# Adding the shift of two modulated channel norms on ScalarE instead of GpSimd

**Profile.** The page is one execution under the profiler, slowest core; times in us unless marked ns, Lnnn a source line. Parts: engine busy times, 40 slices in busy tenths (PEclk is TensorE's granted clock), DMA queues, the critical chain, the costliest instruction groups (busy, mean ns, idle before and its releaser), DMA issues. The chain is left out here.

```text
span 5765.7 us, 68405 instructions
## 1 busy us (share of the span) xinstructions
PE 4935.8 (86%) x27225; PEld 2643.7 (46%) x27225; DVE 1748.0 (30%) x3126; ACT 1313.8 (23%) x2082; POOL 608.5 (11%) x475
## 2 busy tenths in 40 slices
PE   6688888897989778999989768777888886999898
PEld 2254654542544533444434325566646642444344
DVE  5433243203620611111100035544515611111222
ACT  2222122102420620222200112323313411222200
POOL 0020120100010010000000022122300001000121
PEclk9898888898999889999999979888999998999999
DMA  3501101111021121111133111110010001111111
GB/s 76 81 19 29 36 7 34 34 30 26 1 71 51 34 84 33 37 40 36 33 107 95 61 34 44 43 44 16 29 41 1 1 27 29 40 36 40 40 31 60
DMA packets 302359, 232.26 MB, mean 40 GB/s; under 512 B 31155, under 2 KB 267366, under 8 KB 302054
## 3 DMA queue, kind: packets, MB, share of 16 engines
q1 hardware_dynamic: 302090, 228.40, 14.1%
HBM read 203.69 MB, written 24.67 MB: 40 GB/s over the span
## 5 line engine op out<-in xcount | busy, mean ns | idle before, releaser
L779 PE MATMUL psum<-ffn_in,up_slots 128*128 128x512 f32 x2816 | 1212.9, 594 | 54.3 <-DMA up_slots<-in_w_up_dram 35.7
L779 PEld LDWEIGHTS psum<-ffn_in,up_slots 128*128 128x128 f32 x2816 | 537.0, 191 | 730.3 <-issue 730.3
L816 DVE SCALAR_TENSOR_TENSOR conv<-u,conv_cols_a,conv 128x1024 f32<-128x1024 f32 x88 | 113.0, 1284 | 983.4 <-ACT conv L798 983.4
L2403 PE MATMUL psum<-hidden,w_slots 128*128 128x512 f32 x704 | 306.2, 597 | 9.6 <-DMA w_slots<-in_ffn_w_down_dram 9.6
L795 ACT ACTIVATE u<-psum 128x512 f32<-128x512 f32 x176 | 105.1, 597 | 892.8 <-PE psum L779 892.8
L2929 PE MATMUL psum<-h,w_slots 128*128 128x512 f32 (+1 forms) x576 | 218.6, 540 | 38.7 <-issue 36.5
L830 POOL TENSOR_TENSOR hidden<-conv 128x1024 f32 x44 | 103.1, 2344 | 1317.4 <-DVE conv L820 1317.4
L2403 PEld LDWEIGHTS psum<-hidden,w_slots 128*128 128x128 f32 x704 | 134.1, 191 | 176.4 <-issue 166.5
L1687 PE MATMUL psum<-x,w_slots 128*128 128x512 f32 x384 | 175.0, 619 | 34.5 <-issue 24.2
L2929 PEld LDWEIGHTS psum<-h,w_slots 128*128 128x128 f32 x576 | 112.5, 197 | 142.2 <-issue 137.3
L1687 PEld LDWEIGHTS psum<-x,w_slots 128*128 128x128 f32 x384 | 76.3, 200 | 133.2 <-issue 133.2
(11 more groups left out here) (575 smaller groups left out, 7821.0 us busy)
## 6 DMA issues: line engine op xcount, KB each, us to landing
mod_slots<-in_w_mod_dram SPq DMA_DIRECT2D x12, 2048.0 KB, 8.0
up_slots<-in_ffn_w_up_dram SPq DMA_DIRECT2D x44, 512.0 KB, 3.8
up_slots<-in_w_up_dram SPq DMA_DIRECT2D x44, 512.0 KB, 3.8
w_slots<-in_w_in_dram SPq DMA_DIRECT2D x38, 512.0 KB, 5.2
w_slots<-in_ffn_w_down_dram SPq DMA_DIRECT2D x8, 1408.0 KB, 12.4
rows_in<-in_x_dram SPq DMA_DIRECT2D x16, 512.0 KB, 3.6
gate_w<-in_w_in_dram SPq DMA_DIRECT2D x16, 512.0 KB, 6.0
gate_store<-gate_out SPq DMA_DIRECT2D x32, 256.0 KB, 2.6
```

Of the source, the lines that this page charges most:

```text
L779: last = nc.tensor.matmul(T.ps[b][:, :], slots[:, q, k, :], h[:, k, j * HALF:(j + 1) * HALF], start=(k == 0), stop=(k == KD - 1))
L816: nc.vector.scalar_tensor_tensor(out=conv[:, q, :], in0=u[:, q, first:first + S], scalar=conv_w[first][:, bass.ds(col, 1)], in1=conv[:, q, :],
L2403: last = nc.tensor.matmul(T.ps[bank][:, :], slots[:, b % 2, k, :], rhs[:, k, j * HALF:(j + 1) * HALF], start=(k == 0), stop=(k == KF - 1))
```

**Timings so far.**

| what | value |
|---|---|
| median of 3 runs | 5772.0 us (5768.3 to 5777.33) |
| the profiled execution, its time and its span | 5767.44 us, 5765.7 us |
| TensorE busy | 4935.8 us (86%) |
| TensorE weight loads busy | 2643.7 us (46%) |
| VectorE busy | 1748.0 us (30%) |
| ScalarE busy | 1313.8 us (23%) |
| GpSimd busy | 608.5 us (11%) |
| mean granted TensorE clock | 0.922 |

**Reference program.**

```python
def rms_norm(x, g):
    xf = x.astype(jnp.float32)
    y = xf * lax.rsqrt(jnp.mean(xf * xf, axis=-1, keepdims=True) + EPS)
    return (y * g.astype(jnp.float32)).astype(x.dtype)

def modulate(x, g, shift, scale):
    return rms_norm(x, g) * (1.0 + scale) + shift

def second_block(x, c, ctx, c_ctx, ...):
    ...
        h = modulate(x, norm1_g[l], sh1, sc1)
        hc = modulate(xc, norm1_g[l], cmod[0], cmod[1])
        lat_out, ctx_out = hybrid_mixer(h, hc, ...)
        x = x + g1 * lat_out
        x = x + g2 * conv_ffn(modulate(x, norm2_g[l], sh2, sc2), w_up[l], ffn_conv_w[l],
                              ffn_conv_b[l], w_down[l])
    ...
    return rms_norm(x, final_norm_g)
```

**Patch.** Inside `channel_rms`, the loop that adds the shift leaves the GpSimd program and is put at the end of the ScalarE program, behind the Exp, as an Identity activation with the shift as its bias. It waits for VectorE's multiply of the same tile, as the GpSimd operation did. Calls without a shift issue the same operations as before. The add of `load_normed`, also on GpSimd, is not touched.

```diff
@@ -315,6 +315,11 @@
                 nc.scalar.activation(inv[:, :], T.psum[:, 0:n], ACT.Ln, scale=1.0 / (kd * P), bias=T.eps[:, 0:1]).then_inc(log_made, 1)
                 act.wait_ge(log_made, 1)
                 nc.scalar.activation(inv[:, :], inv[:, :], ACT.Exp, scale=-0.5).then_inc(inverse_made, 1)
+                if shift is not None:
+                    for k in range(kd):
+                        act.wait_ge(scaled, k + 1)
+                        nc.scalar.activation(dst[:, k, at:at + n], dst[:, k, at:at + n], ACT.Identity, bias=shift[:, k:k + 1]
+                                             ).then_inc(shifted, 1)
 
             @block.tensor
             def _(pe):
@@ -331,16 +336,6 @@
                 for k in range(kd):
                     nc.vector.scalar_tensor_tensor(out=dst[:, k, at:at + n], in0=src[:, k, at:at + n], scalar=gain[:, k:k + 1],
                                                    in1=inv[:, :], op0=ALU.mult, op1=ALU.mult).then_inc(scaled, 1)
-
-            @block.gpsimd
-            def _(pool):
-                if shift is not None:
-                    for k in range(kd):
-                        pool.wait_ge(scaled, k + 1)
-                        nc.gpsimd.tensor_scalar(dst[:, k, at:at + n], dst[:, k, at:at + n], shift[:, k:k + 1], None,
-                                                ALU.add).then_inc(shifted, 1)
-
-
```

**Forecast.** The prediction took the kernel as bound stage by stage by barriers, with GpSimd last in the two shifted norms. Cutting their tails of 27.76 and 28.02 us to 12.1 saves 31.6 us: 5740.5 us, between 5732 and 5749.

**Effect.** Faster: a run takes 0.58% less time than it did.

The kernel after takes 5738.21 us (median of 4 runs, 5736.68 to 5742.9), against 5771.59 us (5768.3 to 5777.33) for the kernel before in the same comparison. The ratio is 0.9942 with a 95% interval of 0.9925 to 0.996, so 33.4 us less, with 23 to 43 us inside the interval. The profiled execution took 5736.86 us with a span of 5735.1 us.

A forecast was written before the change was run, and what follows sets the result against it.

The forecast's parts named there:

- The end of the stage: In the two shifted norms GpSimd sets the stage's end; tails of 27.76 and 28.02 us each become 12.1 us.
- 31.6 us forecast: Summed gain of both shifted norms: (27.76 - 12.1) + (28.02 - 12.1) us.
- Pace or interference: In the second shifted norm GpSimd adds take about 3.2 us a tile; they seem to slow VectorE, 12.16 against 9.65 us.
- ScalarE's price: In each shifted norm's tail, ScalarE keeps up with VectorE and only its last operation sticks out, 1.35 us with handover.
- the handover: Estimated 0.12 us added to ScalarE's last operation of 1.23 us at each shifted norm's end.
- the tail that a free shift would leave: 10.74 us from VectorE's start to the next transfer, read from the unshifted norm of the first feed-forward block.
- The way to the other side: In the shifted norms, table loads, code fetches and slowed VectorE: 3.6 us a tile adds about 6 us, 5778 us; slower 0.01.
- TensorE's clock: Gives nothing back: granted clock 0.50 idle ahead of both stages, 1.00 from about ten microseconds after either feed-forward product begins.

**Why the prediction was right.**

**The end of the stage.** The main cause of the gain is that GpSimd's eight adds per norm no longer hold the barrier at the end of the stage. The prediction claimed just that: GpSimd set the barrier in the two shifted norms, and everything behind it would start earlier by the same amount. Call the time from VectorE's first multiply to the first transfer of the next stage the tail. Before, GpSimd's eight adds ran for 25.5 us behind VectorE's first multiply and the next stage's first transfer came 28.0 us after that multiply. With the adds on ScalarE they ran for 9.52 us, at VectorE's pace, and the transfer came after 11.9 us. The adds became 16.0 us shorter and the tail 16.1 us shorter, in each of the two norms; 32.2 us in the timeline, 33.4 us (23 to 43) in the medians, 31.6 us forecast. That the medians agree with the forecast to 2 us is in part luck, since the median of the kernel before alone moved by 2.8 us from one set of runs to the next (5771.59 and 5768.75); the tails are the firmer evidence. The forecast time itself is 0.1 us off its own sum, as 5772.0 - 31.6 is 5740.4 and not 5740.5. With the adds of only the second norm on ScalarE the kernel gained 14.5 us (9 to 22), with the unchanged norm's tail at its old 27.8 us.

**Pace or interference.** Of the 16.0 us, an estimated 13 are GpSimd's own pace and 3 its slowing beside VectorE: in the kernel before with GpSimd held back until VectorE had ended, GpSimd took 22.6 us for the same eight adds instead of 25.5 (22.6 - 9.5 and 25.5 - 22.6). That kernel was 8.8 us slower than the one before (5 to 16), because the overlap it lost was worth more than the interference it avoided: its two tails grew by 5.5 us each. VectorE's slowing, 12.15 us against 9.66, was off the path before, since GpSimd ended some 15 us after it.

**ScalarE's price.** The forecast was that ScalarE would keep up with VectorE, and that its last add would stick out by 1.23 us, the duration of another Identity in the same kernel, plus 0.12 for the handover. It kept up, but not for the reason given. The prediction called 1.228 us no more than VectorE's pace of 9.65/8 us, and that is 1.206 us, so by its own numbers ScalarE would have fallen a little behind with every tile. It did not because the add took 1.148 us. The price was 1.17 us a norm, measured against the same kernel without the shift (tails of 10.75 and 10.48 us): one add, and 0.02 us in place of the 0.12 for the handover. The Identity that the price was taken from has a scale column besides the bias column, and the add has a bias column only. On tiles of this size an Exp without either column took 1.057 us, the add with one 1.148 us and that Identity with two 1.228 us, so the second column is the likely cause of the difference; no run changed it alone. The Trainium skill, ScalarE: Activation LUTs, What ACT_TABLE_LOAD costs, gives about 280 ns plus 0.833 ns an element with a bias column, an estimate of 1.13 us for 1024 elements, and 93 ns for each further column; the trace agrees nearly, with 1.148 and with 1.228 - 1.148 = 0.080 us. The other small miss was the tail that a free shift would leave: 10.74 us was taken from a feed-forward norm for both, and without its shift the first shifted norm has 10.48. The two misses, 0.18 us twice and 0.26 once, make up the 0.6 us between 31.6 and 32.2.

**No table load.** The way to the other side, by which the kernel would have got 6 us slower, was a table load and code fetch for each add and a VectorE slowed to over 3.2 us a tile. It did not happen: ScalarE went from Exp to Identity with no load between, all sixteen adds took 1147 to 1150 ns, and VectorE's eight multiplies took 9.66 us with and without them. The Trainium skill, ScalarE: Activation LUTs, Table sets: the hidden batching unit, says that cheap functions such as identity are in every set; the trace agrees, with no load ahead of the adds in either norm.

**TensorE's clock.** It was forecast to give nothing back. The rows of the second feed-forward product and, as stretches of ten microseconds from its start, its granted clock (the number behind the POOL columns), before and after:

```profile
4845.04 25.43 PE L779 MATMUL psum<-ffn_in,up_slots 128*128 128x512 f32 x54 [35.70 <-DMA up_slots<-in_w_up_dram]
...
4845.00:4855.00 10.00, 9.96 (x19) 4.46 (x20) 0.07 (x1) 2.08 (x3) 0.00 (x0) 0.80 0.52 130
...
4812.89 47.68 PE L774 MATMUL psum<-ffn_in,up_slots 128*128 128x512 f32 x107 [19.65 <-DMA up_slots<-in_w_up_dram]
...
4812.90:4822.90 10.00, 10.00 (x20) 4.54 (x21) 0.00 (x0) 2.55 (x3) 0.00 (x0) 0.85 0.49 124
```

TensorE's idle time ahead of the second feed-forward product fell from 35.70 to 19.65 us, and the granted clock was 0.50, the lower of its two levels (1.2 GHz), in the idle stretch both times. In the first ten microseconds of the product it was 0.80 before and 0.85 after, and 1.00 in the next ten both times. It does not follow the idle time: in the kernel without the shift, with the shortest idle time (18.37 us), it was 0.78. The first product behind the first shifted norm moved the same way, from 0.77 to 0.85 in its first ten microseconds, and was at 0.77 without the shift. Five and eight hundredths of ten microseconds are an estimated 1.3 us together, which the total cannot show. So the claim was right in size, though not to the last microsecond.

**What to carry to other kernels.**

When a stage ends at a barrier, look for the engine that finishes last in it, even if it is 11% busy over the whole program, and compare its pace per tile with that of the engine it follows: everything by which the follower is slower, times the number of tiles, is tail. A per-channel add on a whole tile is best put on an engine that keeps up and is idle there; then only its last tile is paid, 1.17 us a norm here. A follower that is slow by itself is not helped by waiting until the engine it interferes with is done (8.8 us slower here); a shorter chain is what helps.

**What the hardware showed that was not expected.**

GpSimd adds and VectorE multiplies with two inputs in SBUF slow each other, and by unequal amounts: next to VectorE the first add takes 4.92 us and the second 3.27 instead of 2.84, while single multiplies take 2.06 to 2.14 us instead of 1.28 and others beside the same add keep 1.27 to 1.28. ScalarE's adds on the same tiles change nothing on VectorE (9.66 us with and without them), and they keep their 1.147 to 1.150 us when GpSimd adds run beside them. The Trainium skill, SBUF — State Buffer, Who interferes with whom, states that VectorE with two SBUF inputs contends with a GpSimd instruction that reads SBUF, and that ScalarE waits for no one; the traces agree on both. The same page of the Trainium skill, SBUF: two separate sides, also says that whoever starts first holds the shared pair for the whole instruction and the other blocks fully. Here that is not what the rows show: during one add of 4.92 us VectorE went through several multiplies of which only one was slow (2.06 us), and no multiply anywhere was longer than 2.14 us, 0.86 more than its 1.28. The measurement decides: in this pairing the delay came in pieces of 0.8 us or so and not as one block of 2.8.

GpSimd alone takes 2.84 us for the one-input float32 add on 128x1024, 2.5 times ScalarE's 1.148 us for the same add. That pace belongs to the form of the operation as well as to the engine. In the same kernel `load_normed` adds its shift on GpSimd to tiles of the same size, as a TENSOR_TENSOR whose second input is the shift, broadcast over the tokens, and that takes 1.90 us (line view of the kernel before):

```profile
L228 POOL TENSOR_TENSOR h<-h,mods x2: 1899/1900/1900, 3320.8 to 3326.1; 128x1024 f32<-128x1024 f32 x2
```

The shifted norms were not run with that form on GpSimd. At 1.90 us a tile it would still trail VectorE's 1.2.
